# A new order of the first stage on all engines of an eight-core trunk kernel, with wider moving operands: 96 columns in the additions, 114 in the state products

## The chip, the cores and the metric

The kernel runs on the eight cores of one Trainium2 chip. Each core has a tensor engine (PE), a vector engine (DVE), a scalar engine (ACT), a GpSimd engine (POOL) and a sync engine (SP), which only issues transfers here. The engines run their own lists of instructions in order and meet at semaphores. Every core computes 64 of the 512 output rows. The metric is the device time of the slowest core in microseconds (us); less is better.

## What is computed

A trunk of two layers on 512 rows of 1024 features, with 16 meta rows ahead of them. Layer 0 mixes by a diagonal complex state-space recurrence with a gated linear unit, layer 1 by windowed attention; each is followed by a gated feed-forward network. The change lies in the mixer of layer 0 alone. It has 64 groups of 16 features, with 64 complex states each:

```python
    u = h.astype(jnp.float32).reshape(bsz, length, SSM_GROUPS, SSM_GROUP)
    dt = jnp.exp(log_dt.astype(jnp.float32))[:, None]
    lam_bar = jnp.exp(lam * dt)
    ...
    b_bar = ((lam_bar - 1.0) / lam)[..., None] * b_mat
    ...
    bu = jnp.einsum('blgp,gnp->blgn', u, b_bar)
    a_seq = jnp.broadcast_to(lam_bar[None, None], (1, length, SSM_GROUPS, SSM_STATE))
    _, states = lax.associative_scan(_linear_recurrence_combine, (a_seq, bu), axis=1)
    y = jnp.real(jnp.einsum('blgn,gpn->blgp', states, c_mat))
    y = y + d_skip.astype(jnp.float32).reshape(SSM_GROUPS, SSM_GROUP) * u
    g = jax.nn.gelu(y.reshape(bsz, length, D_MODEL)).astype(h.dtype)
    return (g @ w_glu_a) * jax.nn.sigmoid(g @ w_glu_b)
```

## The kernel before

Each core takes the rows that its output depends on, in chunks of 8 steps: 50 chunks of history and 18 of its own, so a group has C = 68 columns, of which CS = 67 are used. The 64 groups stand in 32 pairs and are worked through in 8 batches `b` of 4 pairs. After an opening part (exponents, angles, sums of squares for the norm) each batch goes through these steps:

- `power_rows(b)` on PE: 8 transposes of powers that ACT spread out in `spread_power(b)`, into PSUM banks 0 and 1.
- `make_injection(b)` on DVE: three products of those banks with `b_rows`, a 512 KB transfer by SP, into `inject`.
- `additions(b)` on PE: `inject` times the inputs `u_state`, 67 columns at a time. It is 32 matmuls in the code and 64 in the trace, since each float32 matmul shows there as two.
- `states(b)` on DVE: turn the sums by angles, scan over the chunks, turn back, write `state`. The angles come from POOL and ACT (`sum_angles`, `turn_part`, `double_sines`).
- `reads(b)` on POOL: five products and sums over `c_pair` that make `read`; `lags(b)` on PE multiplies it with `bbar_pair`, ACT copies the result to `k_lag`, and SP places it in `k_toep` with four transfers (`place_lags`).
- `outputs(b)` on PE: the state products (`state` by `read`, 36 columns) and the products of `k_toep` with the batch's own inputs (18 columns). ACT applies the gelu, SP stores the result to `y_dram` and brings it back as one tile of `glu_in` (`store_outputs`, `place_outputs`).

The inputs are multiplied by a gain (`gain_steps(i)`, on ACT for i = 0, 2, 3 and on POOL for i = 1) and by the inverse norm (`norm_steps(i)`, DVE) in four quarters; a quarter is two batches. `start_products` begins the products of the gated unit: five tiles of `glu_in` ahead of `outputs(7)`, two more behind it, the eighth tile last. From there on the rest of the kernel is one long run of weight products that SP feeds through a ring of 19 chunks of 1 MB.

What sets the order is the order in which the calls stand in each engine's block: before, one opening sequence and one loop over the batches on each engine, with waits on semaphores counted by batch. `inject`, `state` and the PSUM banks have two buffers, `read` has three.

## Time and profile before

| | us |
|---|---|
| median of 3 runs | 392.41 (391.37 to 392.62) |
| the profiled execution | 394.73 |
| its span, slowest core (core 0) | 393.0 |
| spans of cores 0 to 7 | 393.0, 381.8, 380.9, 390.1, 381.6, 391.2, 390.7, 378.6 |
| busy on core 0: PE, DVE, ACT, POOL | 345.0, 143.3, 93.6, 69.6 |
| chain that ended last on core 0, by engine | PE 74%, DVE 9%, POOL 7%, ACT 3%, DMA 3% |

The page's numbers are those of core 0. Its strip of the span shows two parts: until about 128 us DVE, ACT and POOL are busy beside PE, and PE is full in some slices only; after that PE alone is full up to the end. The granted clock of PE, which takes two levels, 2.4 GHz (1.00) and 1.2 GHz (0.50), is mixed in the first part and 1.00 in the weight products.

### The profile page before, as it was taken

How to read it: one execution, taken by the hardware profiler on the slowest of the kernel's cores; microseconds unless marked ns; L12 is line 12 of the kernel's file. 1: busy time of each engine (PE TensorE's matmuls, PEld its weight loads, DVE VectorE, ACT ScalarE, POOL GpSimd, SP SyncE). 2: the span in 40 equal slices, each digit the busy share in tenths (PEclk: the TensorE clock that was granted, in tenths of full speed). 3: DMA queues.
4: the chain of work that ended last, by engine and by line, in shares of the span. 5: the costliest groups of instructions: out<-in, count | busy, mean ns of one | idle time of the engine just before them, and what ended most of it. 6: DMA issues, size and time to landing. Idle time of an engine off the chain costs nothing.

```text
span 393.0 us, 7917 instructions; the slowest of 8 cores (378.6 to 393.0 us)
## 1 busy us (share of the span) xinstructions
PE 345.0 (88%) x3394; PEld 278.9 (71%) x3394; DVE 143.3 (36%) x390; ACT 93.6 (24%) x259; POOL 69.6 (18%) x67
## 2 busy tenths in 40 slices
PE   0976567859796999999999999999999988999993
PEld 0755467758696999999999999999777423333430
DVE  6898827967901122422222220000055312111103
ACT  2695594822011212100000000110204320000000
POOL 2199995766000000000000000000100000000000
PEclk9998886997988899999999999999999999999998
DMA  7998848987715999999999999986898079999700
GB/s 179 326 334 234 188 111 202 285 246 176 179 26 155 339 339 341 347 352 339 333 322 344 334 341 338 334 296 217 289 355 317 3 232 329 312 334 383 335 2 27
DMA packets 29523, 102.90 MB, mean 262 GB/s; under 512 B 11184, under 2 KB 16432, under 8 KB 18736
## 3 DMA queue, kind: packets, MB, share of 16 engines
q1 hardware_dynamic: 29488, 102.39, 81.0%
q8 instruction: 27, 0.44, 0.4%
q14 instruction: 8, 0.07, 0.0%
HBM read 97.34 MB, written 0.85 MB: 250 GB/s over the span
## 4 chain that ended last, share of the span: by engine, by line
PE 74%; DVE 9%; POOL 7%; issue 3%; ACT 3%; DMA 3%; ACTq 0%; DVEq 0%; POOLq 0%
PE banks L1218 40%; PE banks L1234 19%; PE banks L1156 2%; PE banks L1094 2%; POOL read L471 2%; PE banks L1113 2%; POOL read_t L468 2%; POOL read L467 2%; DMA glu_in<-y_dram 1%; PE banks L1134 1%; PE banks L1141 1%; PE banks L1256 1%; POOL cell_angle L438 1%; ACT u_flat L551 1%; PE banks L1391 1%
## 5 line engine op out<-in xcount | busy, mean ns | idle before, releaser
L1218 PE MATMUL banks<-x_in,ring 128*128 128x144 f32 x448 | 56.1, 286 | 0.0
L1218 PEld LDWEIGHTS banks<-x_in,ring 128*128 128x128 f32 x448 | 55.2, 190 | 1.0 <-issue 1.0
L1218 PE MATMUL banks<-x_in,more 128*128 128x144 f32 x320 | 39.5, 286 | 0.0
L1218 PEld LDWEIGHTS banks<-x_in,more 128*128 128x128 f32 x320 | 39.3, 190 | 0.0
L502 POOL TENSOR_TENSOR residual<-residual,vecs 128x512 f32<-128x512 f32 x1 | 1.0, 1042 | 184.9 <-ACT square L669 184.9
L1218 PE MATMUL banks<-a_in,more 128*128 128x144 f32 x256 | 31.5, 286 | 0.0
L1218 PEld LDWEIGHTS banks<-a_in,more 128*128 128x128 f32 x256 | 31.4, 190 | 0.0
L684 ACT ACTIVATE gate<-gate 128x144 f32<-128x144 f32 x22 | 7.1, 323 | 76.9 <-DVE gate L958 76.9
L1094 PE MATMUL banks<-u_flat,inject 128*64 128x67 f32 x512 | 21.0, 251 | 4.9 <-DVE inject L876 4.2
L1235 PE MATMUL banks<-ring,x_in 128*64 128x512 f32 x56 | 25.0, 595 | 0.0
L1234 PE MATMUL banks<-ring,x_in 128*64 128x512 f32 x56 | 25.0, 595 | 0.0
L1094 PEld LDWEIGHTS banks<-u_flat,inject 128*64 128x64 f32 x512 | 19.6, 163 | 6.3 <-DVE inject L876 5.0
L1113 PE MATMUL banks<-read,bbar_pair 128*16 128x128 f32 x256 | 12.3, 327 | 12.3 <-POOL read L471 6.4
L1234 PE MATMUL banks<-more,x_in 128*64 128x512 f32 (+1 forms) x56 | 21.8, 535 | 0.6 <-DVE x_in L1034 0.6
L1235 PE MATMUL banks<-more,x_in 128*64 128x512 f32 (+1 forms) x56 | 21.8, 535 | 0.0
L1218 PEld LDWEIGHTS banks<-glu_in,ring 128*128 128x128 f32 x160 | 21.2, 202 | 0.0
L1218 PE MATMUL banks<-glu_in,ring 128*128 128x144 f32 x160 | 21.2, 298 | 0.0
L471 POOL TENSOR_TENSOR read<-read,read_t 128x1024 f32<-128x1024 f32 x8 | 19.8, 2480 | 0.6
L467 POOL TENSOR_TENSOR read<-c_pair,powr 128x512 f32<-128x512 f32 x16 | 17.3, 1082 | 12.1 <-PE banks L1141 12.1
L960 DVE TENSOR_TENSOR up<-banks,rstd_row 128x144 f32<-128x144 f32 x22 | 6.7, 307 | 33.0 <-PE banks L1218 33.0
L1067 PE MATMUL banks<-squares,consts 128*128 128x272 f32 x32 | 10.1, 490 | 9.6 <-ACT squares L517 9.6
L1113 PEld LDWEIGHTS banks<-read,bbar_pair 128*16 128x16 f32 x256 | 8.4, 110 | 14.2 <-issue 6.9
(243 smaller groups left out, 568.7 us busy)
## 6 DMA issues: line engine op xcount, KB each, us to landing
ring<-in_weights SPq DMA_DIRECT2D x48, 1024.0 KB, 16.2
more<-in_weights SPq DMA_DIRECT2D x36, 1024.0 KB, 14.5
b_rows<-in_b_rows SPq DMA_DIRECT2D x8, 512.0 KB, 9.3
k_toep<-k_lag SPq DMA_DIRECT2D x32, 128.0 KB, 4.4
u_flat<-in_steps SPq DMA_DIRECT2D x4, 544.0 KB, 8.9
residual<-in_residual SPq DMA_DIRECT2D x1, 576.0 KB, 21.0
y_dram<-y_act SPq DMA_DIRECT2D x8, 72.0 KB, 5.4
glu_in<-y_dram SPq DMA_DIRECT2D x8, 72.0 KB, 5.7
```

Of the source, the lines that this page charges most:

```text
L467: TT(read[:, b % READS, :, i, 1:], c, power[:, 0].unsqueeze(3).to_broadcast(shape), ALU.mult)
L468: ins = TT(read_t[:, :, i], other, crossed.unsqueeze(3).to_broadcast(shape), ALU.mult)
L471: TT(table, table, read_t[:].rearrange("p r i t q -> p (r i) (t q)"), ALU.add).then_inc(read_ready, 1)
L684: nc.scalar.activation(gate[:, it % 3, :], gate[:, it % 3, :], ACT.Silu).then_inc(gate_ready, 1)
L960: TT(up[:, it % 3], bank(n + 1, all_cols(False)), rstd_row[:, 0:L], ALU.mult).then_inc(taken, 1)
L1067: ins = nc.tensor.matmul(banks[:, 5, 0:4 * C], same_step, squares[:, i % 2, g:g + 4, :].rearrange("p g c -> p (g c)"), start=i == 0 and g ...
L1094: ins = nc.tensor.matmul(part_of(banks[j * STATE:(j + 1) * STATE, 2 + 2 * (b % 2) + i], r_, CS), inject[:, b % 2, 2 * i + part, r_, j * ST ...
L1113: ins = nc.tensor.matmul(pair[:, :, :, j], bbar_pair[:, b % 2, i, r_, j * GROUP:(j + 1) * GROUP], read[:, b % READS, r_, i, 0:T], start=i ...
L1156: ins = nc.tensor.matmul(bank(n, wide_cols(False)), weight(n * KB + k), glu_in[:, k, :], start=k == 0, stop=k == KB - 1)
L1218: ins = nc.tensor.matmul(bank(n, cols), w, source(k), start=k == 0, stop=k == count - 1)
L1234: nc.tensor.matmul(o[0:CHUNK], first_tokens, first_weights, start=first, stop=last)
L1235: return nc.tensor.matmul(o[CHUNK:P], second_tokens, second_weights, start=first, stop=last)
```

## The change

Every engine gets a list of calls written out one by one in place of the opening sequence and the loop. Some code becomes a function so that it can be placed (`finish_angles`, `steps_rstd`, `lag_skips`, `states` on DVE; `negate_powers`, `negate_b`, `scale_vectors` on ACT), and the waits that the old order made needless are written into the functions. `y_stored` becomes two semaphores, one per buffer. The work of DVE, ACT and POOL is the same in kind and count, but for one more clear of 96 columns and a longer one on POOL.

On PE the moving operand of the additions grows from 67 to 96 columns and that of the state products from 36 to 114. The columns beyond the old ones are those that follow in memory: the next group's inputs or the next state block, and zeros behind the last ones, for which `u_flat` and `state` get 96 cleared columns. What they produce lands in columns that the next pair starts afresh or that nobody reads. Since an addition now reads into the next group, the last batch of a quarter also waits for the next quarter's norm: additions 1, 3 and 5 wait for `norm_steps` 1, 2 and 3.

```diff
-        u_flat = sb("u_flat", [P, GROUPS * C], scope=s5)
+        u_flat = sb("u_flat", [P, GROUPS * C + WIDE], scope=s5)
...
-        state = sb("state", [P, 2, 2 * GB * OUTS], scope=s5)
+        state = sb("state", [P, 2, 2 * GB * OUTS + WIDE], scope=s5)
...
-        def part_of(ap, n, count):
-            return ap[..., n * count:(n + 1) * count]
+        def wide(ap, first, count=WIDE):
+            return ap[..., first:first + count]
...
             load_b_rows(2)
+            load_chunk(EARLY_CHUNKS)
+            load_b_rows(3)
+            load_chunk(EARLY_CHUNKS + 1)
             place_lags(0)
-            load_b_rows(3)
+            load_b_rows(4)
             place_lags(1)
-            load_chunk(EARLY_CHUNKS)
-            for b in range(BATCHES):
-                if b + 4 < BATCHES:
-                    load_b_rows(b + 4)
-                store_outputs(b)
-                if b + 2 < BATCHES:
-                    place_lags(b + 2)
-                if EARLY_CHUNKS + 1 + b < FIRST_SLOTS:
-                    load_chunk(EARLY_CHUNKS + 1 + b)
-                place_outputs(b)
+            load_chunk(EARLY_CHUNKS + 2)
+            load_b_rows(5)
+            place_lags(2)
+            load_chunk(EARLY_CHUNKS + 3)
+            store_outputs(0)
+            place_lags(3)
+            load_b_rows(6)
+            load_chunk(EARLY_CHUNKS + 4)
+            store_outputs(1)
+            place_lags(4)
+            place_outputs(0)
+            store_outputs(2)
...
+            store_outputs(6)
+            load_chunk(EARLY_CHUNKS + 5)
+            place_outputs(5)
+            place_outputs(6)
+            store_outputs(7)
+            place_outputs(7)
...
+            nc.gpsimd.memset(u_flat[:, GROUPS * C:], 0.0)
             nc.gpsimd.memset(half_pi[:], math.pi / 2).then_inc(pads_cleared, 1)
-            pool.wait_ge(turn_angle_ready, 1)
+            gain_steps(1)
             sum_angles(0)
+            reads(0)
+            nc.gpsimd.memset(state[:], 0.0).then_inc(pads_cleared, 1)
             sum_angles(1)
-            pool.wait_ge(powers_ready, 1)
-            pool.wait_ge(c_scaled, 1)
-            reads(0)
-            gain_steps(1)
-            nc.gpsimd.memset(state[:], 0.0).then_inc(pads_cleared, 1)
+            sum_angles(2)
             double_sines(0)
-            sum_angles(2)
-            pool.wait_ge(c_scaled, 2)
             reads(1)
+            reads(2)
             sum_angles(3)
-            reads(2)
             double_sines(1)
-            for b in range(3, BATCHES):
-                reads(b)
-                if b - 1 < PARTS:
-                    double_sines(b - 1)
+            reads(3)
+            reads(4)
+            double_sines(2)
+            reads(5)
+            double_sines(3)
+            reads(6)
+            reads(7)
...
+            spread_power(0)
+            negate_powers()
+            read_starts(0)
+            gain_steps(0)
+            negate_b()
+            turn_part(0)
             spread_power(1)
-            turn_part(0)
             place_bbar(0)
-            act.wait_ge(c_scaled, 1)
-            read_starts(0)
             side(0)
+            spread_power(2)
+            place_bbar(1)
+            gain_steps(2)
+            spread_power(3)
+            read_starts(1)
             side(1)
-            place_bbar(1)
-            act.wait_ge(c_scaled, 2)
-            for b in range(1, READS):
-                read_starts(b)
             lags(0)
+            place_bbar(2)
             turn_part(1)
-            spread_power(2)
             lags(1)
-            place_bbar(2)
-            spread_power(3)
+            spread_power(4)
+            read_starts(2)
             turn_part(2)
             lags(2)
+            side(2)
+            place_bbar(3)
             turn_part(3)
+            read_starts(3)
             load_table(1, ACT.Gelu_apprx_tanh)
-            for b in range(BATCHES):
-                if b >= 1 and b + 3 < BATCHES:
-                    spread_power(b + 3)
-                if b + 2 < BATCHES:
-                    if b >= 1:
-                        place_bbar(b + 2)
-                        read_starts(b + 2)
-                    side(b + 2)
-                gelu(b)
-                if b >= 1 and b + 2 < BATCHES:
-                    lags(b + 2)
-                if b == 0:
-                    gain_steps(2)
-                    act.wait_ge(rest_loaded, 32)
-                    nc.scalar.mul(q_bias[:], vecs[:, VEC["b_q"]:VEC["b_q"] + KB], SCALE).then_inc(q_bias_ready, 1)
-                    nc.scalar.mul(neg_sink[:], sink[:], -1.0).then_inc(neg_sink_ready, 1)
-                if b == 2:
-                    gain_steps(3)
+            gelu(0)
+            spread_power(5)
+            read_starts(4)
+            lags(3)
+            side(3)
+            gelu(1)
+            place_bbar(4)
+            place_bbar(5)
+            side(4)
+            gain_steps(3)
+            scale_vectors()
...
+            scale_c(0, PB, c_first_t)
+            lag_skips()
+            finish_angles()
+            steps_rstd()
+            make_injection(0)
+            norm_steps(0)
+            dve.wait_ge(clock_kept, 1)
+            scale_c(PB, PAIRS, c_rest_t)
+            make_injection(1)
+            norm_steps(1)
+            make_injection(2)
+            states(0)
+            states(1)
+            make_injection(3)
+            norm_steps(2)
+            make_injection(4)
+            states(2)
+            states(3)
+            make_injection(5)
+            norm_steps(3)
+            states(4)
+            make_injection(6)
+            states(5)
+            make_injection(7)
+            states(6)
+            states(7)
...
-                                ins = nc.tensor.matmul(part_of(banks[j * STATE:(j + 1) * STATE, 2 + 2 * (b % 2) + i], r_, CS),
+                                ins = nc.tensor.matmul(wide(banks[j * STATE:(j + 1) * STATE, 2 + 2 * (b % 2) + i], r_ * CS),
                                                        inject[:, b % 2, 2 * i + part, r_, j * STATE:(j + 1) * STATE],
-                                                       u_state[:, b * GB + 2 * r_ + j, 0:CS], start=part == 0, stop=part == 1)
+                                                       wide(u_flat, (b * GB + 2 * r_ + j) * C), start=part == 0, stop=part == 1)
...
-                            nc.tensor.matmul(part_of(banks[rows, 6 + b % 2], r_, 2 * OUTS),
+                            nc.tensor.matmul(wide(banks[rows, 6 + b % 2], 2 * r_ * OUTS, WIDE + OUTS),
                                              read[:, b % READS, r_, i, 1:T + 1].rearrange("p t q -> p (t q)")[:, rows],
-                                             part_of(state[:, b % 2], i * PB + r_, 2 * OUTS), start=i == 0, stop=False)
+                                             wide(state[:, b % 2], (i * PB + r_) * 2 * OUTS, WIDE + OUTS), start=i == 0, stop=False)
...
             power_rows(0)
             keep_clock()
+            power_rows(1)
             additions(0)
-            power_rows(1)
             lags(0)
+            power_rows(2)
+            power_rows(3)
             additions(1)
             lags(1)
-            power_rows(2)
-            for b in range(BATCHES):
-                if b == BATCHES - 1:
-                    pe.wait_ge(k_copied, BATCHES)
-                    start_products(range(EARLY_PRODUCTS), range(EARLY_TILES))
-                outputs(b)
-                if b + 2 < BATCHES:
-                    lags(b + 2)
-                if b + 2 < BATCHES:
-                    additions(b + 2)
-                if b + 3 < BATCHES:
-                    power_rows(b + 3)
+            additions(2)
+            outputs(0)
+            lags(2)
+            power_rows(4)
+            outputs(1)
+            additions(3)
+            lags(3)
+            power_rows(5)
+            outputs(2)
+            lags(4)
+            additions(4)
+            outputs(3)
+            power_rows(6)
+            additions(5)
+            lags(5)
+            outputs(4)
+            power_rows(7)
+            lags(6)
+            additions(6)
+            outputs(5)
+            lags(7)
+            additions(7)
+            outputs(6)
+            pe.wait_ge(k_copied, BATCHES)
+            start_products(range(EARLY_PRODUCTS), range(EARLY_TILES))
+            outputs(7)
```

At the start of the stage, PE's list before: the sums of squares (L1067), the first `power_rows` (L1078), six products that keep the clock (L1163), the additions of batch 0 (L1094), then `power_rows(1)` and the lags (L1113, L1117).

```order
L1067 MATMUL banks<-squares,consts 128x272 x16
L1078 MATMUL banks<-consts,wide_power 128x128 x8
L1163 MATMUL banks<-consts 128x384 x6
L1094 MATMUL banks<-u_flat,inject 64x67 x32
L1078 MATMUL banks<-consts,wide_power 128x128 x8
L1113 MATMUL banks<-read,bbar_pair 16x128 x16
L1117 MATMUL banks<-d_lag,consts 16x32 x4
L1094 MATMUL banks<-u_flat,inject 64x67 x32
```

The same place on PE now:

```order
L1137 MATMUL banks<-squares,consts 128x272 x16
L1148 MATMUL banks<-consts,wide_power 128x128 x8
L1239 MATMUL banks<-consts 128x384 x6
L1148 MATMUL banks<-consts,wide_power 128x128 x8
L1168 MATMUL banks<-u_flat,inject 64x96 x32
L1189 MATMUL banks<-read,bbar_pair 16x128 x16
L1193 MATMUL banks<-d_lag,consts 16x32 x4
L1148 MATMUL banks<-consts,wide_power 128x128 x16
L1168 MATMUL banks<-u_flat,inject 64x96 x32
```

`power_rows(1)` now stands ahead of the first additions, and `power_rows` 2 and 3 ahead of the second.

On ACT, before, the third quarter's gain (L551, 16 instructions) stands behind the first gelu (L618), which follows the load of the gelu's table (L509), the last turn part's end (L568) and a side row (L597):

```order
L568 ACTIVATE half_sine<-half_sine 128x520
L509 ACT_TABLE_LOAD
L509 ACTIVATE table_loads<-ones 128x1
L597 COPY decay_row<-decay 128x4x64
L618 ACTIVATE y_act<-banks 128x144
L551 ACTIVATE u_flat<-u_flat,consts 128x68 x16
L657 ACTIVATE q_bias<-vecs 128x8
```

On ACT now, from the end of the first turn part (L595) to the first copy of lags (L641), with L572 the spreads of `spread_power`:

```order
L595 ACTIVATE half_sine<-half_sine 128x520
L572 COPY wide_power<-powr 128x512 x2
L614 COPY bbar_pair<-nat 64x8x16 x2
L625 COPY decay_row<-decay 128x4x64
L572 COPY wide_power<-powr 128x512 x2
L614 COPY bbar_pair<-nat 64x8x16 x2
L578 ACTIVATE u_flat<-u_flat,consts 128x68 x16
L572 COPY wide_power<-powr 128x512 x2
L632 COPY read<-c_pair 128x8x16
L625 COPY decay_row<-decay 128x4x64
L641 COPY k_lag<-banks 128x256
```

The third quarter's gain moved from behind the first gelu to ahead of the first copy of lags, and `spread_power(1)` moved from ahead of the first turn part to behind it.

## Rows read from the trace of the kernel before

**Rows 1.** Cores: span and mean granted clock, the slowest and the fastest core.

```profile
core 0: 393.0 us, clock 0.953
...
core 7: 378.6 us, clock 0.964
```

**Rows 2.** Timeline, core 0, PE: start, duration (us), what, count, idle before and releaser.

```profile
124.95 3.25 PE L1156 MATMUL banks<-glu_in,ring 128*128 128x144 f32 x12 [3.24 <-DMA glu_in<-y_dram]
127.99 21.18 PE L1218 MATMUL banks<-glu_in,ring 128*128 128x144 f32 x160
```

**Rows 3.** Timeline, core 7, PE, a pause and the products around outputs 7.

```profile
82.59 0.92 PE L1078 MATMUL banks<-consts,wide_power 128*128 128x128 f32 x7 [2.29 <-issue]
...
108.07 7.13 PE L1156 MATMUL banks<-glu_in,ring 128*128 128x144 f32 x56
```

**Rows 4.** Timeline, core 0, DVE, the starts of its steps.

```profile
19.81 0.45 DVE L856 TENSOR_REDUCE banks<-banks 128x68 f32<-128x272 f32 x1 [1.22 <-PE banks L1067]
...
24.84 0.68 DVE L874 TENSOR_TENSOR inject<-banks,b_rows 128x512 f32<-128x512 f32 x1
...
27.17 1.09 DVE L845 TENSOR_TENSOR banks<-c_pair,banks 128x896 f32<-128x896 f32 x1
...
30.34 0.42 DVE L890 TENSOR_TENSOR d_lag<-skip,consts 128x256 f32<-128x256 f32 x1
...
34.39 0.70 DVE L909 TENSOR_TENSOR zt<-banks,turn 128x536 f32<-128x536 f32 x1
...
39.30 1.29 DVE L881 TENSOR_TENSOR u_flat<-u_flat,rstd_steps 128x1088 f32<-128x1088 f32 x1
...
59.13 2.06 DVE L881 TENSOR_TENSOR u_flat<-u_flat,rstd_steps 128x1088 f32<-128x1088 f32 x1 [2.88 <-ACT u_flat L551]
...
108.61 0.23 DVE L926 SCALAR_TENSOR_TENSOR state<-banks,zt 64x72 f32<-64x72 f32 x1
```

**Rows 5.** Groups by form, core 0, DVE, 30 to 110 us: busy, mean ns | idle before.

```profile
L874 DVE TENSOR_TENSOR inject<-banks,b_rows 128x512 f32<-128x512 f32 x7 | 4.8, 692 | 15.1 <-PE banks L1078 15.0
```

**Rows 6.** The same group on core 7.

```profile
L874 DVE TENSOR_TENSOR inject<-banks,b_rows 128x512 f32<-128x512 f32 x7 | 4.8, 692 | 7.3 <-PE banks L1078 7.2
```

**Rows 7.** Timeline, core 0, ACT, steps of the opening and one gain.

```profile
22.95 1.12 ACT L545 COPY wide_power<-powr 128x512 f32<-128x512 f32 x2
...
27.55 0.59 ACT L586 COPY bbar_pair<-nat 64x128 f32<-64x128 f32 x2
...
55.13 3.97 ACT L551 ACTIVATE u_flat<-u_flat,consts 128x68 f32<-128x68 f32 x16
```

**Rows 8.** Timeline, core 0, PE, steps of several batches and one pause.

```profile
39.50 1.09 PE L1078 MATMUL banks<-consts,wide_power 128*128 128x128 f32 x8
40.52 0.43 PE L1134 MATMUL banks<-state,read 128*64 128x36 f32 x8
...
41.02 0.41 PE L1134 MATMUL banks<-state,read 128*64 128x36 f32 x8
...
49.17 3.59 PE L1094 MATMUL banks<-u_flat,inject 128*64 128x67 f32 x64
...
77.90 1.09 PE L1113 MATMUL banks<-read,bbar_pair 128*16 128x128 f32 x32
...
78.98 2.09 PE L1094 MATMUL banks<-u_flat,inject 128*64 128x67 f32 x64
...
85.63 0.92 PE L1078 MATMUL banks<-consts,wide_power 128*128 128x128 f32 x7 [4.31 <-issue]
```

**Rows 9.** Stretches, core 0: length, PE busy (count), granted clock, DMA share, GB/s.

```profile
44.00:46.00 2.00, 0.00 (x0) 0.88 0.80 137
...
48.00:50.00 2.00, 2.00 (x46) 0.50 0.86 227
...
70.00:72.00 2.00, 2.00 (x62) 1.00 1.09 273
```

**Rows 10.** Timeline, core 0, POOL, the last step of one `reads`.

```profile
60.12 3.31 POOL L471 TENSOR_TENSOR read<-read,read_t 128x1024 f32<-128x1024 f32 x1
```

134 lines of the change are left out of this document (86 added, 48 removed).

## The prediction, made before the changed kernel ran

> **What bounds the kernel now.** I read the cores first [rows 1]: the slowest takes 393.0 us, the fastest 378.6, both in one execution. The PE timelines say where those 14.4 us arise. On core 0 the products that open the gated unit end at 127.99 [rows 2], so 393.0 - 128.0 = 265.0 are left; on core 7 they end at 108.07 + 7.13 = 115.2 [rows 3], which leaves 263.4. The rest is one row of weight products on PE and equal within 1.6 us. So the time is the end of the first stage plus about 264, and the change is in the first stage only.
>
> Within it I followed DVE [rows 4]. From 30.34 on it has nothing but injections, norms and states. An injection takes 27.17 - 24.84 = 2.33, states take 39.30 - 34.39 = 4.91, a norm 1.29. Seven injections, eight states and three norms are 16.3 + 39.3 + 3.9 = 59.5 us, so DVE alone could be through at 89.8. It ends at 108.8. The 19 us between are idle time: 15.1 ahead of injections, waiting for `power_rows` [rows 5], 2.88 ahead of the third quarter's norm, waiting for the gain on ACT, and 0.77 by which that norm took 2.06 in place of 1.29 [rows 4], and 0.42 for `lag_skips`. On core 7 the wait ahead of injections is 7.3 [rows 6]. So DVE is near its floor on a quiet core already, and what can be won is its idle time: about 10 us on a quiet core, about 18 on a disturbed one.
>
> PE has two paces. At the full level the 64 matmuls of one additions take 2.09, at the low level 3.59 [rows 8], and the granted clock is 0.50 in one stretch where PE was full and 1.00 in another [rows 9]. The low stretch came right after one in which PE had nothing to do.
>
> **The change part by part.** The sum goes along DVE, from 30.34.
>
> Opening. `lag_skips` (0.42) moves ahead of the norm's root, and `finish_angles` behind the first `scale_c`; both now stand where DVE was idle for 1.22 [rows 4], so they cost nothing. Should the cover be too short, the root starts later by tenths. POOL's quarter gain moves ahead of the first angles, when POOL waits; if it holds DVE up there it costs at most 2.1 (the longest POOL step, 3.31 [rows 10], less those 1.22), and the idle time under (a) would hide most of that. Injection 0 and norm 0 change places: same sum. Line start 30.34, and 59.5 of work: 89.8.
>
> (a) Idle ahead of injection 2. ACT spreads the powers for `power_rows(1)` behind the first turn part now. That part ended at 27.55 behind a spread of 1.12 [rows 7]; without the spread and with one short copy ahead it ends near 26.8, the spread near 27.9. PE then has `power_rows(1)` 1.02 (40.52 - 39.50), additions, lags 1.08 (78.98 - 77.90) and `power_rows(2)` 1.02 [rows 8]. Additions of 96 columns scale from the rows: 2.09 x 96/67 = 2.99, low 3.59 x 96/67 = 5.14. At the full level injection 2 can start at 27.9 + 6.1 = 34.0; with all steps at the low level (the others doubled) at 27.9 + 11.4 = 39.3. DVE is there at 30.34 + 2.33 + 1.29 = 34.0. Between 0 and 5.3, I take the middle, 2.7: PE has some 3 us of nothing just before, which led to the low level elsewhere [rows 9], and the row of additions that is nearest in kind lies at either level.
>
> (b) The waits of 15.1 and 2.88. The third gain, 3.97 on ACT [rows 7], moves from behind the first gelu to the time of injection 2; the spread for `power_rows(3)` stands behind it, and its cover is states 0 and 1, 9.8 us on DVE before injection 3 wants it. `power_rows(b)` stands earlier in PE's list for every batch, so these waits go. What is late next is PE itself. Per batch it has `power_rows` 1.02, additions 2.99, lags 1.08 and outputs. Four pairs of outputs took 4 x 0.50 (41.02 - 40.52) = 2.0. Eight matmuls of 67 columns take 2.09/8 = 0.26, of 114 columns 0.44; they took half of 0.50, so outputs grow by 4 x 0.19 to 2.8. That is 7.9 a batch on PE against 2.33 + 4.91 + 0.48 = 7.7 on DVE. Both are full now: 8 x 0.2 = 1.6, and some 0.4 where additions 7 stand behind lags 7; I take 2.0, from 0 (all overlaps) to 4 (every handover late by half a us). The new waits of additions 1, 3 and 5 for the next quarter's norm are behind that norm on DVE by one injection or more.
>
> (c) Norms beside POOL. The norm that met a POOL step took 0.77 longer [rows 4], and the POOL step of that time 3.31 [rows 10]. All three later norms now fall into `reads`. The first is in idle time, two are on the line: 2 x 0.77 = 1.5, from 0 to 2.3. By the Trainium skill, "SBUF — State Buffer", Who interferes with whom, a DVE instruction with two SBUF inputs and a GpSimd one that reads SBUF lock each other out for a whole instruction; waits as long as the 3.31 row would make it 6.6 in place of 1.5, and the time 382, still inside what I forecast.
>
> (d) PE's pauses without a releaser: 4.31 on core 0 [rows 8], 2.29 on core 7 [rows 3], at the same matmul of a `power_rows`. Before, part of it was beside DVE's work; with PE full it counts whole. Between 0 and 4.3 I take 2.3, the quiet core's, because SP's list has fewer 1 MB chunks in that part now. By the Trainium skill, "Runtime: NRT & Kernel Launch", Instruction fetch mechanics, code comes in blocks and crossing one is mostly hidden; if these pauses are that, the rule says 0 and the time 375, while the rows show otherwise.
>
> DVE then ends at 89.8 + 2.7 + 2.0 + 1.5 + 2.3 = 98.3. States 7 run beside PE, which from the start of states 7 has outputs 6 (2.8), 40 matmuls of early products at 7.13/56 (5.1), outputs 7 (2.8) and the other 56 (7.1) [rows 3]: 17.8 - 4.9 = 12.9 behind DVE's end, 111.2. The last tile's way through memory made PE wait 3.24 on core 0 [rows 2] and not at all on core 7. SP now issues a chunk of weights just ahead of it. For the slowest core I take half, 1.6, from 0 to 3.2: 112.8.
>
> With the rest of core 0, 265.0, the span is 377.8. The execution profiled took 394.73 for a span of 393.0, so 1.7 come on top: 379.5. The median of the runs, 392.4, is 2.3 below the profiled execution; less these 2.3 it is **377.2 us**, which I predict. With all terms at their low ends it would be 10 less, with all at the high ends 9 more.
>
> **The rivals.**
>
> *Four cores fall back again (faster, but less).* Before, cores lay 14.4 apart [rows 1]. Against a repeat: PE is fuller and its operands longer, so there are fewer idle stretches with a low one behind them [rows 9]. For it: the pauses under (d) have nothing to do with the operands. My sum holds 2.3 + 1.6 of the 14.4 already; the other 10.5 come on top: 388.
>
> *The wider operands are paid in full (no change).* If DVE's idle time only changes its place, the columns cost 0.9 + 0.8 a batch, 13 in all, on top of 377.2: 390. For it: both engines are full, and PE's list has no slack left. Against: with PE at 7.9 a batch against DVE's 7.7 only the difference can show.
>
> *The low level lasts (slower).* At the low level a batch costs PE 2.0 + 5.1 + 2.2 + 5.6 = 14.9, so every us of it puts PE 0.47 us behind. The forecast is 15 below the median, so 32 us at the low level beyond (a) are the point from which it is slower. Core 0's mean clock of 0.953 [rows 1] is 2 x 0.047 x 393 = 37 us at the low level in the whole run, core 7's 27. A stage in which DVE and PE wait for each other at every handover would keep it: 45 us give 377.2 + 21 = 398. For it: longer operands cost most at that level. Against: from about 60 us on PE has no idle time in this order.
>
> **How the numbers follow.** Chances: forecast (367 to 386) 0.58, four slow cores (388) 0.20, operands paid in full (390) 0.11, low level lasting (398) 0.11. The range leaves out the last, a part of the third and the lowest corner of the forecast: 369 to 391. What a measurement of this kernel can tell from no change is about 0.3%, 1.2 us. Faster: 0.58 + 0.20 + 0.04 = 0.82; same 0.05 and slower 0.02 from the third, which spreads around the median; slower 0.11 + 0.02 = 0.13.
>
> **What would show it.** After: DVE's idle time ahead of injections falls from 15.1 to about 5, the 2.88 ahead of the norm is gone, one idle piece of 0 to 5 stands ahead of injection 2, DVE's last state is near 98, the opening products end near 113 and the rest is 264 to 265. Additions take near 3.0 and outputs near 2.8. The spans of the cores lie closer than 14 us. I am wrong if `power_rows` still holds up DVE by 10 us, if PE shows long low stretches behind 60 us, or if the rest of the kernel is no longer 264.

## The result, and the profile after

The ratio to the kernel before is 0.9854, 95% interval [0.9812, 0.9897]: 392.5 x 0.9854 = 386.8 us against the 377.2 predicted. (This ratio and those below leave out executions in which some cores ran longer at a lower granted clock; the median over all four, 388.8, holds two of them.) The profiled execution took 386.18 for a span of 384.3. So 1.5% were won where 3.9% had been forecast: the direction came, and less than half of the size.

The cores after, all eight (span, mean granted clock; before, [rows 1]):

```profile
core 0: 376.6 us, clock 0.980
core 1: 384.1 us, clock 0.973
core 2: 379.5 us, clock 0.981
core 3: 375.4 us, clock 0.983
core 4: 382.9 us, clock 0.974
core 5: 374.6 us, clock 0.983
core 6: 384.3 us, clock 0.971
core 7: 377.5 us, clock 0.983
```

The reader is to see two groups. Cores 0, 3, 5 and 7 take 374.6 to 377.5, which is the forecast (span 377.8) or better. Cores 1, 4 and 6 are 5 to 10 us behind, at a lower clock; core 2 lies between. One late core sets the time.

DVE on core 6, the slowest (timeline: start, duration, what, count, idle time before and what ended it; the answer to [rows 4]):

```profile
31.59 0.69 DVE L926 TENSOR_TENSOR inject<-banks,b_rows 128x512 f32<-128x512 f32 x1
...
39.07 0.69 DVE L926 TENSOR_TENSOR inject<-banks,b_rows 128x512 f32<-128x512 f32 x1 [3.73 <-DMA b_rows<-in_b_rows]
...
48.67 0.71 DVE L959 TENSOR_TENSOR zt<-banks,turn 128x536 f32<-128x536 f32 x1 [2.39 <-PE banks L1168]
...
65.28 0.72 DVE L959 TENSOR_TENSOR zt<-banks,turn 128x536 f32<-128x536 f32 x1 [0.81 <-ACT decay_row L625]
...
81.11 0.69 DVE L926 TENSOR_TENSOR inject<-banks,b_rows 128x512 f32<-128x512 f32 x1 [1.61 <-PE banks L1148]
...
84.54 0.72 DVE L959 TENSOR_TENSOR zt<-banks,turn 128x536 f32<-128x536 f32 x1 [1.00 <-PE banks L1168]
...
93.77 0.72 DVE L959 TENSOR_TENSOR zt<-banks,turn 128x536 f32<-128x536 f32 x1 [1.62 <-PE banks L1168]
...
100.12 0.72 DVE L959 TENSOR_TENSOR zt<-banks,turn 128x536 f32<-128x536 f32 x1 [1.45 <-PE banks L1168]
...
104.77 0.23 DVE L976 SCALAR_TENSOR_TENSOR state<-banks,zt 64x72 f32<-64x72 f32 x1
```

And its groups of states and of injections, from 30 to 110 us, which answer to [rows 5] and [rows 6]:

```profile
L959 DVE TENSOR_TENSOR zt<-banks,turn 128x536 f32<-128x536 f32 x8 | 5.7, 712 | 7.3 <-PE banks L1168 6.5 <-ACT decay_row L625 0.8
...
L926 DVE TENSOR_TENSOR inject<-banks,b_rows 128x512 f32<-128x512 f32 x7 | 4.8, 691 | 5.8 <-DMA b_rows<-in_b_rows 3.7 <-PE banks L1148 1.9
```

The states' group on core 5, the fastest:

```profile
L959 DVE TENSOR_TENSOR zt<-banks,turn 128x536 f32<-128x536 f32 x8 | 5.7, 712 | 5.3 <-PE banks L1168 3.8 <-ACT decay_row L625 1.4
```

The 15.1 us of waiting for `power_rows` [rows 5] are down to 1.9, and the 2.88 ahead of a norm are gone: the order did what it was for. But new pieces stand there: 3.73 for the transfer of the rows of `B` (`b_rows`), 2.39 and others ahead of states, 0.81 for a side row. The waits ahead of states are there on the fastest core too, 5.3 in all.

PE on core 6: additions, a pause with what follows it, the end of the stage; then the pause's place and the end on core 5, the fastest:

```profile
70.63 2.86 PE L1168 MATMUL banks<-u_flat,inject 128*64 128x96 f32 x64
...
77.97 0.36 PE L1217 MATMUL banks<-u_flat,k_toep 128*64 128x18 f32 x5 [2.76 <-issue]
...
79.11 1.97 PE L1148 MATMUL banks<-consts,wide_power 128*128 128x128 f32 x8
81.01 3.31 PE L1168 MATMUL banks<-u_flat,inject 128*64 128x96 f32 x64
...
111.80 9.07 PE L1232 MATMUL banks<-glu_in,ring 128*128 128x144 f32 x56 [1.64 <-DMA glu_in<-y_dram]
120.70 1.51 PE L1308 MATMUL banks<-glu_in,ring 128*128 128x144 f32 x11
```

```profile
72.53 0.35 PE L1217 MATMUL banks<-u_flat,k_toep 128*64 128x18 f32 x5 [0.24 <-issue]
...
110.95 1.27 PE L1308 MATMUL banks<-glu_in,ring 128*128 128x144 f32 x9
```

Additions take 2.86 at the full level (2.99 predicted), outputs four pairs of 0.63, 2.5 (2.8 predicted). The same outputs pause 2.76 on core 6 and 0.24 on core 5. Behind the long pause `power_rows` take 1.97 and the additions 3.31: PE is at its low level again. The products that open the gated unit end at 120.70 on core 6 and at 110.95 on core 5; what is left is 263.6 on both. So all of the difference arises before 121 us, as before.

SP's list on core 6 shows what is being moved at those times:

```profile
27.32 0.33 SPq L350 DMA_DIRECT2D b_rows<-in_b_rows  x1
...
68.90 1.31 SPq L360 DMA_DIRECT2D ring<-in_weights  x1
...
103.16 0.45 SPq L360 DMA_DIRECT2D ring<-in_weights  x1
```

The rows of the third batch are issued at 27.32 behind four chunks of weights and the residual, and DVE gets them at 39.07, 11.8 later. A chunk of 1 MB is issued at 68.90, into the time of the pause, and another at 103.16, ahead of the last tiles.

What ends the pause stands in the DMA queues. From 75.4 to 76.4 us core 6 has, beside the transfers (queue, kind: packets, MB, share of the 16 DMA engines):

```profile
q8 instruction: 1, 0.02, 5.5%
```

It is one packet of instructions, 16,384 bytes; from 67.8 to 75.4 and from 76.4 to 78 that queue has none. The pause runs from 75.2 to 78.0 and the packet lands at 76.3. On all six cores that pause over 1 us at this place, PE goes on 1.3 to 1.6 us behind such a landing, so I take the queue for that of PE's program. On core 5 the packet lands at 71.1, ahead of its place at 72.3. The pause of 4.31 in [rows 8] ends 1.4 behind a landing as well.

### The profile page after: what moved, and what is told of

Read it like the earlier page. It is cut to its first block, busy times and chain, and to the rows that moved or that the text cites. A ratio compares the mean times of both kernels' runs of the same rounds, so it can differ in the third digit from the quotient of the medians.

```text
span 384.3 us, 7935 instructions; the slowest of 8 cores (374.6 to 384.3 us)
## 1 busy us (share of the span) xinstructions
PE 349.0 (91%) x3394; PEld 284.3 (74%) x3394; DVE 145.3 (38%) x390; ACT 93.2 (24%) x259; POOL 70.9 (18%) x68
## 4 chain that ended last, share of the span: by engine, by line
PE 78%; DVE 10%; DMA 8%; issue 2%; SPq 1%; ACT 0%; DVEq 0%; ACTq 0%
PE banks L1308 41%; PE banks L1324 19%; PE banks L1168 4%; DMA b_rows<-in_b_rows 3%; PE banks L1232 2%; PE banks L1210 2%; DMA glu_in<-y_dram 2%; DMA k_toep<-k_lag 2%; PE banks L1148 1%; PE banks L1217 1%; PE banks L1346 1%; PE banks L1189 1%; PE banks L1481 1%; DVE inject L928 1%; DMA lam<-in_lam 1%
## 5 line engine op out<-in xcount | busy, mean ns | idle before, releaser
L1168 PE MATMUL banks<-u_flat,inject 128*64 128x96 f32 x512 | 27.0, 272 | 0.0
L1168 PEld LDWEIGHTS banks<-u_flat,inject 128*64 128x64 f32 x512 | 25.5, 157 | 1.2 <-issue 1.0
L1148 PE MATMUL banks<-consts,wide_power 128*128 128x128 f32 x64 | 11.3, 334 | 9.7 <-ACT wide_power L572 5.2
L1210 PE MATMUL banks<-state,read 128*64 128x114 f32 x256 | 19.1, 269 | 0.7 <-issue 0.6
L1308 PE MATMUL banks<-glu_in,ring 128*128 128x144 f32 x160 | 19.8, 286 | 0.0
L1308 PEld LDWEIGHTS banks<-glu_in,ring 128*128 128x128 f32 x160 | 19.7, 190 | 0.0
L497 POOL TENSOR_TENSOR read<-read,read_t 128x1024 f32<-128x1024 f32 x8 | 19.0, 2369 | 0.6
```

What stands on the lines that cost most here:

```text
L497: TT(table, table, read_t[:].rearrange("p r i t q -> p (r i) (t q)"), ALU.add).then_inc(read_ready, 1)
L1148: ins = nc.tensor.transpose(banks[:, i, r_ * P:(r_ + 1) * P], wide_power[:, i, r_].rearrange("p q t -> p (q t)"), ident)
L1168: ins = nc.tensor.matmul(wide(banks[j * STATE:(j + 1) * STATE, 2 + 2 * (b % 2) + i], r_ * CS), inject[:, b % 2, 2 * i + part, r_, j * STAT ...
L1210: nc.tensor.matmul(wide(banks[rows, 6 + b % 2], 2 * r_ * OUTS, WIDE + OUTS), read[:, b % READS, r_, i, 1:T + 1].rearrange("p t q -> p (t q ...
L1308: ins = nc.tensor.matmul(bank(n, cols), w, source(k), start=k == 0, stop=k == count - 1)
```

## The experiments

All ratios are to the kernel before, with their 95% intervals; the changed kernel has 0.9854 [0.9812, 0.9897]. Line numbers in a variant differ from the changed kernel's by up to three. My theory after the result was that transfers of weights inside the stage throw single cores back. The rivals: the wide columns are a price, the pauses belong to their places in the program, PE's own pace through its program makes them.

**Order and columns apart.** The order alone, with the old widths:

```diff
-  wide(u_flat, (b * GB + 2 * r_ + j) * C)
+  wide(u_flat, (b * GB + 2 * r_ + j) * C, CS)
...
-  wide(state[:, b % 2], (i * PB + r_) * 2 * OUTS, WIDE + OUTS)
+  wide(state[:, b % 2], (i * PB + r_) * 2 * OUTS, 2 * OUTS)
```

> The changed kernel with the additions back at 67 columns and the state products back at 36; the new order, its waits and its DMA list stay. Theory A (the order brings the gain, the columns are a price on PE): PE needs 1.02 + 2.09 + 1.08 + 2.0 = 6.2 us a batch in place of 7.6, less than DVE's 7.7, so the late handovers on DVE between 81 and 100 us (1.3 to 1.9 each) shrink by 1 us each and the time is 2 to 5 us below the changed kernel: 382 to 384, ratio to the kernel before 0.973 to 0.980. Rival B (the columns of zeros keep the clock up): PE has more idle time, the granted clock between 50 and 100 us falls below 0.90 on most cores, additions at the low level take 3.6 again, and the time is 2 to 8 us above the changed kernel: 389 to 395, ratio 0.99 to 1.01.

Measured: 0.9765 [0.9718, 0.9811]. Both theories saw something true. A stretch on core 1 (length, PE busy (count), granted clock, DMA share, GB/s) and a pause on core 6:

```profile
60.00:70.00 10.00, 8.78 (x131) 0.55 0.80 180
```

```profile
75.02 0.51 PE L1217 MATMUL banks<-u_flat,k_toep 128*64 128x18 f32 x5 [4.09 <-issue]
```

The clock does fall without the columns, to 0.55 here from 60 to 70 us, where every core of the changed kernel had 1.00, and the kernel is still 0.9% (3.5 us) faster, the two intervals just not touching. In this order the columns cost more than the clock they keep.

The columns alone, in the old order:

```diff
-  part_of(banks[...], r_, CS), ..., u_state[:, b * GB + 2 * r_ + j, 0:CS]
+  count = CS if b % 2 and r_ == PB - 1 and j else WIDE
+  wide(banks[...], r_ * CS, count), ..., wide(u_flat, (b * GB + 2 * r_ + j) * C, count)
...
-  part_of(state[:, b % 2], i * PB + r_, 2 * OUTS)
+  wide(state[:, b % 2], (i * PB + r_) * 2 * OUTS, WIDE + OUTS)
```

> The kernel before in its old order, with 96 columns in the additions (67 remain in the last pair of each odd batch, so that no new wait is needed) and 114 in the state products. Theory A (columns are a price on PE, hidden where DVE waits for something else): additions 2.9 at the full level, outputs 2.6, no stretch of the low level shorter by more than a few us, the time 0 to 6 us above the kernel before: ratio 1.00 to 1.015. Rival B (the columns keep the clock up): the stretches at 0.50 between 46 and 50 us go, the cores lie closer together, and the time is 2 to 6 us below the kernel before: ratio 0.985 to 0.995.

Measured: 0.9937 [0.9894, 0.9980], so here they gain 0.6%. Core 0: its injections, as in [rows 5], and the stretch from 100 to 110 us:

```profile
L874 DVE TENSOR_TENSOR inject<-banks,b_rows 128x512 f32<-128x512 f32 x7 | 4.8, 692 | 16.7 <-PE banks L1078 16.7
```

```profile
100.00:110.00 10.00, 7.90 (x181) 1.00 0.77 183
```

The wait for `power_rows` stays (16.7 against 15.1), so all that was won of it is the order's. The clock from 100 to 110 is 1.00; the kernel before had 0.85 there. By the ratio, rival B is right for the old order and theory A for the new one. (The line numbers are those of the kernel before.)

**The third batch's rows.** They are loaded behind two chunks in place of four and the residual; the four go later, three chunks around 50 to 57 us:

```diff
-  for i in range(EARLY_CHUNKS): load_chunk(i)
-  sp.dma_start(residual[:], residual_in)
+  for i in range(2): load_chunk(i)
   load_b_rows(2)
-  load_chunk(EARLY_CHUNKS)
+  load_chunk(2)
   load_b_rows(3)
-  load_chunk(EARLY_CHUNKS + 1)
+  load_chunk(3)
+  sp.dma_start(residual[:], residual_in)
   place_lags(0)
   load_b_rows(4)
+  load_chunk(EARLY_CHUNKS)
   place_lags(1)
-  load_chunk(EARLY_CHUNKS + 2)
+  load_chunk(EARLY_CHUNKS + 1)
   load_b_rows(5)
+  load_chunk(EARLY_CHUNKS + 2)
```

> The changed kernel with the rows of the third batch (b_rows 2) no longer queued behind four chunks of 1 MB and the residual: only two chunks stand ahead of them, the others and the residual behind. Theory C (the 2.2 to 4.8 us of DVE idle ahead of injection 2 are the landing of that transfer, 11 us after its issue at 27.3): the landing falls to 3 to 6 us, the idle time to 1 or less or to what PE's power_rows then set (1 to 2), the time to 2 to 3 us below the changed kernel, ratio 0.977 to 0.981. Rival (the chain of the spread on ACT and power_rows on PE ends just as late, as the prediction had it): the wait changes its releaser to power_rows and is shorter by less than 1 us, ratio 0.983 to 0.987.

Measured: 0.9854 [0.9810, 0.9898], no gain. DVE and PE on core 1:

```profile
36.98 0.69 DVE L928 TENSOR_TENSOR inject<-banks,b_rows 128x512 f32<-128x512 f32 x1 [2.16 <-PE banks L1150]
...
67.20 0.72 DVE L961 TENSOR_TENSOR zt<-banks,turn 128x536 f32<-128x536 f32 x1 [6.17 <-ACT decay_row L627]
```

```profile
64.38 1.26 PE L1191 MATMUL banks<-read,bbar_pair 128*16 128x128 f32 x19 [3.35 <-issue]
```

The releaser ahead of injection 2 is now `power_rows`, at 1.7 to 2.6 on the eight cores instead of 2.2 to 4.8: the chain that the prediction named stands right behind the transfer, 1 us earlier. What was won came back as a new wait: with three chunks moved to 50 to 57 us, PE pauses 3.35 in the lags of batch 3, ACT copies those lags late, the side row stands behind the copy in ACT's list, and DVE waits 6.17 for it. On the eight cores this wait is 0.8 to 6.2, against 0.6 to 2.5 in the changed kernel.

**The chunk at the pause.** Moved behind the last tile's placing, alone:

```diff
   load_b_rows(6)
-  load_chunk(EARLY_CHUNKS + 4)
   store_outputs(1)
...
   place_outputs(7)
+  load_chunk(EARLY_CHUNKS + 4)
```

> The changed kernel with the 1 MB chunk that it issues at 67 to 69 us moved behind the last tile's placing, at 113. Theory D (PE's pause without a releaser at the outputs of batch 3, 0.2 to 3.3 us, is its own instructions coming in behind that chunk): the pause is 0.6 or less on all cores, the low level that follows it on the cores with a long pause (additions 3.3 to 4 in place of 2.86) goes, the slowest cores' early stage ends 3 to 5 us sooner, the time is 3 to 5 us below the changed kernel: 381 to 383, ratio 0.970 to 0.978. Rival (the pause belongs to the place in the program, whatever else moves): it stays 1 to 3 us on half of the cores and the ratio stays within 0.983 to 0.988.

Measured: 0.9743 [0.9703, 0.9783]. The pause at the outputs of batch 3, 1.0 to 3.25 on six cores of the changed kernel, is left on core 4 alone, a little above the 0.6 expected:

```profile
73.31 0.36 PE L1216 MATMUL banks<-u_flat,k_toep 128*64 128x18 f32 x5 [0.76 <-issue]
```

Seven cores keep the granted clock at 1.00 from 50 to 100 us, and DVE ends between 97.9 and 101.6 (98.8 to 106.1 in the changed kernel). One transfer of 1 MB, moved, is worth 1.1%, 4.4 us: the largest gain here from one line moved. The forecast held 2.3 us for such a pause.

With the chunk at 103 us moved as well:

```diff
-  load_chunk(EARLY_CHUNKS + 5)
   place_outputs(5)
...
   place_outputs(7)
   load_chunk(EARLY_CHUNKS + 4)
+  load_chunk(EARLY_CHUNKS + 5)
```

> The changed kernel with two chunks of 1 MB moved behind the last tile's placing: the one issued at 67 to 69 us, as in the run with that one alone (ratio 0.9743), and the one issued at 103, just ahead of the placing of the last three tiles. Theory E (the last tiles' waits on PE, 0 to 3.6 us a core, are the placing queued behind that second chunk): they fall to 0.5 or less on all cores, the slowest core's opening products end 1 to 2 us sooner, ratio 0.969 to 0.972. Rival (the way through memory, store and placing, takes 8 us by itself and the products come just too soon): waits of 1 to 3 us stay on half of the cores, ratio 0.973 to 0.977.

Measured: 0.9698 [0.9652, 0.9745]. Five cores have no wait for the last tile (the 56 products of core 6 take 7.13 in one piece); three still have one, up to 1.97 on core 0:

```profile
111.19 2.07 PE L1231 MATMUL banks<-glu_in,ring 128*128 128x144 f32 x12 [1.97 <-DMA glu_in<-y_dram]
```

The step is smaller than the intervals, so the ratio does not part the theories. The rows say that the chunk was part of the wait and not all of it.

On top of that, `additions` ahead of `lags` in batches 6 and 7:

```diff
-  lags(6); additions(6); outputs(5); lags(7); additions(7); outputs(6)
+  additions(6); lags(6); outputs(5); additions(7); lags(7); outputs(6)
```

> As the run with both chunks late, and on PE the additions of batches 6 and 7 ahead of the lags of their batches. Theory F (DVE's idle 1.3 to 1.9 us ahead of states 6 and again ahead of states 7 is the lags, 1.1 us, standing ahead of the additions): each falls by 0.9 to 1.1, DVE ends 2 us sooner and the ratio is 0.964 to 0.968. Rival (PE is full there, so what is moved ahead only pushes the outputs and their way through memory back): DVE ends 2 us sooner, the products end as before, ratio 0.969 to 0.975.

Measured: 0.9746 [0.9701, 0.9792]. Of the two handovers of DVE (0.9 to 2.0 without the swap, two on seven cores) one is left on every core, of 0.9 to 2.1. DVE ends about 1 us sooner, PE starts the early products where it did (95.2 to 98.3; 94.8 to 97.7 without the swap). The rival holds: PE is the bound at that end.

**The chunk at the next place.** As a cross-check the chunk of 68 us was not taken out but issued a little later, at 72 to 75 us:

```diff
-  load_chunk(EARLY_CHUNKS + 4)
   store_outputs(1)
   place_lags(4)
   place_outputs(0)
+  load_chunk(EARLY_CHUNKS + 4)
```

> The changed kernel with the chunk that it issues at 67 to 69 us issued one or two steps of SP's list later, behind the placing of the first tile, at 74 to 77 us. Theory D (PE comes to places 64 of its own matmul instructions apart where it needs more of its program, and waits there if a chunk is in flight): the pause at the outputs of batch 3 (72 to 78 us) falls to 0.8 or less, and the next place, 64 instructions on, at the lags of batch 5 or the outputs of batch 4 (79 to 83 us), where the changed kernel pauses 0.4 to 0.6, pauses 1.5 to 4 on half of the cores or more; ratio 0.975 to 0.988. Rival (the pause belongs to the outputs of batch 3, or only the number of chunks in the stage counts): no pause over 1 us at the later place, or 1 to 3 us still at the old one.

Measured: 0.9750 [0.9709, 0.9792]. Core 6, PE, with the stretch between its two pauses (length, then busy time and count of PE, the weight loads, DVE, ACT and POOL, clock, DMA share, GB/s):

```profile
73.41 0.35 PE L1217 MATMUL banks<-u_flat,k_toep 128*64 128x18 f32 x5 [0.77 <-issue]
...
82.65 0.31 PE L1193 MATMUL banks<-d_lag,consts 128*16 128x32 f32 x7 [3.42 <-issue]
```

```profile
73.40:82.60 9.20, 5.82 (x126) 5.28 (x126) 8.96 (x19) 2.10 (x6) 9.12 (x7) 0.96 0.91 205
```

On core 6 the long pause moved to the next place, 3.42; between the two lie 126 matmuls and 126 weight loads. On the other six both are 0.5 us or less, so the expectation of half of the cores missed. Core 4 has 2.21 at the old place:

```profile
74.92 0.43 PE L1217 MATMUL banks<-u_flat,k_toep 128*64 128x18 f32 x5 [2.21 <-issue]
```

```profile
73.80 0.70 SPq L360 DMA_DIRECT2D ring<-in_weights  x1
```

This pause began at 72.7, ahead of the issue of the chunk at 73.80; lag tables and a tile had just been issued. So a chunk in flight is one way to a long pause and not the only one. What decides whether a core meets it is not shown.

**Few transfers.** Chunks 5 to 9 behind the last tile, the residual and chunks 2 to 4 at 27 to 43 us, with the swap:

```diff
+  load_b_rows(2); load_chunk(2); load_b_rows(3); load_chunk(3)
+  sp.dma_start(residual[:], residual_in)
+  place_lags(0); load_b_rows(4); load_chunk(EARLY_CHUNKS); place_lags(1)
...
   place_outputs(7)
+  for i in range(EARLY_CHUNKS + 1, FIRST_SLOTS): load_chunk(i)
```

> As the run with both chunks late and the additions swapped, and three more chunks behind the last tile's placing; of the first four chunks two are issued ahead of the rows of the third batch, two and the residual behind. Theory G (transfers of 1 MB in this stage hold up the rows of the third batch, the lag tables and PE's instructions): the idle time ahead of injection 2 is 1 to 2 in place of 2 to 4, the wait for the side row 0.8 or less on all cores, no pause of PE over 1 us between 55 and 85 us, DVE's last state on all cores between 94 and 98, the cores within 4 us of each other, ratio 0.955 to 0.963. Rival (moved transfers are missed later, when the products ask for their weights): the first stage ends as early, but the rest grows from 263.5 by 2 us or more, ratio 0.965 to 0.975.

Measured: 0.9750 [0.9693, 0.9806]. Six cores are at 373.4 to 375.5, core 1 at 378.8, and core 3, at 381.0, sets the time. DVE and ACT there:

```profile
64.66 0.72 DVE L957 TENSOR_TENSOR zt<-banks,turn 128x536 f32<-128x536 f32 x1 [3.65 <-ACT decay_row L623]
```

```profile
63.89 0.37 ACT L639 COPY k_lag<-banks 128x256 f32<-128x256 f32 x1 [3.19 <-PE banks L1191]
```

The chain is that of the run with the rows early: lags late on PE, their copy on ACT, the side row behind it. Cores 1 and 3 also wait 2.3 and 2.1 for the last tile, with no chunk issued ahead of it. What comes behind the opening products did not grow (264.3 on this core), so the rival is out.

The same with narrow operands (the first diff on top):

> As the run with few chunks in the first stage, with 67 columns in the additions and 36 in the state products. Theory A (the columns are a price): 0.8 a batch less on PE, the ratio 0.005 to 0.01 below the same kernel with the wide operands. Rival B (with the pauses gone the wide operands hold the granted clock at 1.00 from 50 us on, and the narrow ones don't): the clock falls to 0.6 to 0.9 in stretches between 50 and 120 us, and the ratio is the same or up to 0.01 above the wide one's.

Measured: 0.9693 [0.9632, 0.9753], lower by 0.006 with intervals that overlap; the clock falls to 0.66 to 0.86 in stretches of 10 us behind 50 us on all cores. This pair does not decide between the two.

Three steps moved on top of few transfers, without the swap:

```diff
-  turn_part(0); spread_power(1)
+  spread_power(1); turn_part(0)
...
-  lags(2); side(2)
+  side(2); lags(2)
...
-  lags(3); side(3)
+  side(3); lags(3)
...
-  lags(0); power_rows(2); power_rows(3)
+  power_rows(2); lags(0); power_rows(3)
```

> As the run with few chunks (wide operands, lags ahead of additions in batches 6 and 7 as in the change), and three steps moved: on ACT the second spread of powers ahead of the first turn part, and the side rows of batches 2 and 3 ahead of the lags of the same batch; on PE the third power_rows ahead of the first lags. Theory H (the idle 2 us ahead of injection 2 are the chain spread, power_rows, additions, lags, power_rows with PE at the low level; the side-row wait of up to 3.7 us is ACT waiting for lags that a pause of PE holds up): the idle time ahead of injection 2 is 0.5 or less, no wait for the side row over 0.5, the slowest core 2 to 4 us shorter than in the run with few chunks, ratio 0.962 to 0.969. Rival (PE is the bound from 50 us on, so DVE only waits later): idle time moves to the handovers behind 50 us, ratio 0.970 to 0.975.

Measured: 0.9692 [0.9663, 0.9721]. The waits ahead of injection 2 and for side rows are under 0.3 on all cores. Cores 0, 3, 4 and 6 take 371.7 to 373.4, the others 378 to 379. On core 1, PE and DVE:

```profile
46.51 0.41 PE L1166 MATMUL banks<-u_flat,inject 128*64 128x96 f32 x5 [1.49 <-issue]
...
48.37 1.03 PE L1208 MATMUL banks<-state,read 128*64 128x114 f32 x8 [1.45 <-DMA k_toep<-k_lag]
```

```profile
55.90 0.69 DVE L924 TENSOR_TENSOR inject<-banks,b_rows 128x512 f32<-128x512 f32 x1 [5.10 <-PE banks L1146]
```

PE pauses 1.49 and then waits 1.45 for a lag table that went out between the residual, the rows and a chunk; the granted clock is 0.50 from 48 to 54 us (state products 1.03 a group in place of 0.6), and DVE waits 5.10 for the `power_rows` behind. On core 0 the same pause is 0.84, PE does not wait right behind it, and the clock stays at 1.00. The four late cores also wait 1.9 to 2.2 for the last tile; what holds it up there is not shown. Narrow throughout, and narrow in batches 0, 1, 6 and 7 only (`CS if b in (0, 1, 6, 7) else WIDE`):

> As the wide version of this call, with 67 columns in the additions and 36 in the state products. Theory A (columns are a price): ratio 0.004 to 0.008 below the wide version. Rival B (the clock): stretches of 0.6 to 0.9 on most cores between 50 and 120 us, single cores 5 us behind, and the ratio equal or up to 0.005 above the wide version.

> As the wide version of this call, with narrow operands in batches 0, 1, 6 and 7 and wide ones in batches 2 to 5. If the columns are worth having only where PE would otherwise stand idle (50 to 85 us), this keeps the granted clock at 1.00 there and saves 4 x 1.5 us of PE at the two ends, of which 2 to 3 stand on the path: ratio 0.004 to 0.008 below the wide version and not above the narrow one. If the clock at the two ends needs them too, it falls below 0.9 behind 85 us and the ratio equals the wide version's.

Measured: 0.9663 [0.9618, 0.9708] and 0.9688 [0.9654, 0.9723]: no difference from wide that can be told. Pauses at the outputs of batch 3, which the wide form has on no core, came back: 1.6 to 2.2 on three cores of the mixed one and 1.75 and 1.85 on two of the narrow one. The last chunk had been issued at 42 to 43 us. On core 0 of the mixed form, PE and, from 70.3 to 71.4 us, its program's queue:

```profile
72.74 0.36 PE L1215 MATMUL banks<-u_flat,k_toep 128*64 128x18 f32 x5 [2.23 <-issue]
```

```profile
q8 instruction: 1, 0.02, 5.3%
```

It is the same kind of pause, ending 1.4 behind the landing, without a transfer of weights.

**No weights between 34 us and the last tile.** The residual moves behind the first two chunks, chunks 2 and 3 go at 27 us, chunk 4 behind the last tile:

```diff
   for i in range(2): load_chunk(i)
+  sp.dma_start(residual[:], residual_in)
   load_b_rows(2)
   load_chunk(2)
+  load_chunk(3)
   load_b_rows(3)
-  load_chunk(3)
-  sp.dma_start(residual[:], residual_in)
   place_lags(0)
   load_b_rows(4)
-  load_chunk(EARLY_CHUNKS)
...
-  for i in range(EARLY_CHUNKS + 1, FIRST_SLOTS): load_chunk(i)
+  for i in range(EARLY_CHUNKS, FIRST_SLOTS): load_chunk(i)
```

> As the wide run with three steps moved, and the last chunk and the residual that were still issued between 34 and 43 us are moved too: the residual behind the first two chunks, chunks 2 and 3 at 27 us, chunk 4 behind the last tile's placing. Theory I (weight transfers among the lag tables and PE's instructions are what throws single cores back): no core waits more than 1 us for the lag tables or over 1 us in a pause, no stretch at the low level behind 45 us, all cores between 370 and 374, ratio 0.952 to 0.960. Rival (PE's pauses come from its own pace through the program, or the lag tables' own many small packets): two or more cores are again 5 us behind, ratio 0.964 to 0.970.

Measured: 0.9574 [0.9536, 0.9612], 4.3% below the kernel before and below the changed one. The fastest and the slowest core, then PE on core 0 with the step of POOL that ends just ahead of its first line:

```profile
core 4: 371.6 us, clock 0.985
core 5: 372.7 us, clock 0.991
```

```profile
63.89 1.09 PE L1186 MATMUL banks<-read,bbar_pair 128*16 128x128 f32 x32 [1.66 <-issue]
...
70.06 0.35 PE L1214 MATMUL banks<-u_flat,k_toep 128*64 128x18 f32 x5 [0.51 <-issue]
```

```profile
61.32 2.36 POOL L494 TENSOR_TENSOR read<-read,read_t 128x1024 f32<-128x1024 f32 x1
```

All eight lie within 1.1 us. Against the wide run before it (0.9692) this is a change of transfers alone, and the four cores that were 6 us behind are there. The idle time of 1.66 to 1.93 at the lags of batch 4, on all cores, is none of PE's program: on all eight PE starts 0.2 us behind the end of POOL's `reads(4)`, 61.32 + 2.36 = 63.68 on core 0, and the last packet of its program landed 2.4 us or more before. The view names no releaser, but `lags` wait for `read`. At the outputs of batch 3 nothing over 0.51 is left. The narrow and the mixed form:

> The same with 67 and 36 columns. If transfers are the whole cause, no pause over 1 us here either, and the ratio is at or below the wide one's. If PE's own pace is (shorter matmuls use the program up faster), pauses of 1 to 2 us stay on several cores, at the places 64 matmul instructions apart, where the wide version has none, and the granted clock falls to 0.7 to 0.9 in stretches; ratio the same as the wide one's or up to 0.01 above it.

> The same with narrow operands in batches 0, 1, 6 and 7. Transfers the whole cause: no pause over 1 us, ratio 0.003 to 0.006 below the wide one's. PE's pace: pauses of 1 to 2 us on some cores at the outputs of batch 3, ratio equal to the wide one's.

Measured: 0.9564 [0.9510, 0.9618] and 0.9587 [0.9550, 0.9623]. By these ratios the columns neither cost nor gain what can be measured once the transfers are out of the way. The mixed form has the wide one's pauses, place by place (0.8 or less at the outputs of batch 3), and not the 0.003 to 0.006 that it was to gain. For the narrow form the transfers are not shown to be the whole cause. Its ratio rests on three executions of seven, 374.2 to 376.4 us; three others took 382 to 384, where all six of the wide form lie between 374.2 and 377.9. Its trace is of one of 384.05: five cores pause 1.2 to 1.6 at the outputs of batch 3, and the clock is 0.52 to 0.66 from 50 to 60 us on all eight. Core 6:

```profile
71.43 0.51 PE L1214 MATMUL banks<-u_flat,k_toep 128*64 128x18 f32 x5 [1.59 <-issue]
```

These are the signs that the rival, PE's own pace, had named. One such execution does not decide, so the rival stays open for narrow operands.

## Why the prediction was wrong

The idle time that was to go, and that the rest stays: right. The waits of 15.1 and 2.88 went, the rest is 263.6 (265.0), additions and outputs take what was worked out within 0.3 (2.86 and 2.5 against 2.99 and 2.8).

The opening, "they cost nothing": missed by 0.7 to 1.3. Injection 1 was to start at 30.34 [rows 4]; it starts at 31.1 on core 5 and at 31.59 on core 6.

(a), 2.7 ahead of injection 2: the size was near (2.2 to 4.8), the cause was not, on seven of the eight cores. I followed ACT and PE and left out SP, whose list has the rows behind 4.7 MB. In the order before, DVE came to injection 2 behind the norm of 39.30 [rows 4], at 40.6; now it comes at 39.07 - 3.73 = 35.3, and the landing, hidden before, shows. The run with the rows early shows both links.

(b), 2.0 for handovers between PE and DVE: this is the step that failed, above its own upper end of 4. On core 6 the waits ahead of states that have nothing to do with the pause are 2.39 + 0.81 + 1.62 + 1.45 = 6.3; on core 5 they are 5.3, and no core has less than 4.6. I compared the engines' sums for a batch, 7.9 on PE against 7.7 on DVE, and let only the difference show. PE took less than that, 1.02 + 2.86 + 1.08 + 2.5 = 7.5, and DVE waited all the same: at a handover it waits for steps one behind the other in PE's list. With `additions` ahead of `lags` one of the two late handovers went, about 1 us; what makes up the others was not tested.

(d), 2.3 for PE's pauses: on core 6 DVE waits 1.61 + 1.00 + 0.30 = 2.9 behind the pause, on core 1 4.3, on core 5 nothing. The size was near for the late cores, the reason was wrong. I took the quiet core's pause "because SP's list has fewer 1 MB chunks in that part now". One chunk is enough. It is issued at 67 to 69 us, just ahead of the outputs of batch 3, and I did not set SP's list against PE's. Nor did I count what a pause brings: the low level behind it, which took 0.9 on `power_rows` and 0.45 on one additions of core 6.

By the Trainium skill, "Runtime: NRT & Kernel Launch", Instruction fetch mechanics, an engine's program comes in blocks of 256 instructions over a DMA queue of its own. The 126 matmuls and 126 weight loads between two pauses agree with that spacing, and the packets of 16,384 bytes on a queue of their own with the rest. The page has the crossing mostly hidden; here it took from nothing to 4.3 us [rows 8], so the measurement decides. That the packet comes late because it stands among the chunk's packets is argued from the run that moved the chunk.

(c), 1.5 for norms beside POOL: 1.0 on core 6, 0.4 on core 5 (three norms at 1.62 and 1.42 on average, against 1.29). The longest norm took 2.17, so the waits of a whole POOL step that would have made it 6.6 did not come.

The tail, 12.9 + 1.6: 15.7 on core 6, 12.1 on core 5. The wait for the last tiles is real on five cores, and on core 6 the clock behind it is 0.50 from 113 to 115 us, so that 56 products take 9.07 in place of 7.1.

Added up for core 6, about: 1.3 too little for the opening, 1.0 in (a), 4.3 in (b), 0.6 in (d), 0.5 too much in (c), 1.2 too little for the tail, 1.4 too much for the rest, which gives the 6.5 by which the span is off. The other 3.1 of the 9.6 lie behind the span, 2.9 of them in the last step of the sum: I took off 2.3 because the profiled execution of the kernel before was that much above the median, and this one came out 0.6 below the time of its ratio. On core 5 errors of both signs cancel, so that its span is near the forecast is luck.

Of the rivals, "four cores fall back again" (388) comes nearest: three cores fell back, by 5 to 10 us, and the spans lie 9.7 apart in place of 14.4. That its price fits is in part chance, since it stood on 377.2 and 2.9 of the miss have nothing to do with the cores. Its reason, that the pauses have nothing to do with the operands, holds in part: with the old widths seven cores pause 1.2 to 4.1 at the outputs of batch 3 in this order, but with few transfers the narrow and the mixed form pause there and the wide one does not. "Operands paid in full" is out: the columns cost 3.5 us here, not 13.

What stays open: what makes PE's program late on some cores of the narrow and mixed forms without a chunk in flight, which core meets a chunk, and why the late cores wait for the last tile.

## What to carry to other kernels

When a change lets an engine run earlier, put the DMA queue's list beside the engines' lists too: a transfer that was early enough before can be the next thing that is late. Keep large prefetches out of a stage whose steps wait for small transfers, or put them where nothing is waited for; here this, with three small steps of the order, was worth 2.8%, more than the change itself. Two engines whose sums for a batch are equal still wait for each other at each handover, so follow the steps in their order. And sum for the slowest core: a stall that one core in three meets counts whole.

## What the runs showed of the hardware that I had not expected

PE stops inside a step, with no releaser named, at places 126 matmuls and 126 weight loads apart where this was counted, before the change and in the variants, for 0.2 to 4.3 us, and goes on 1.1 to 1.7 us behind the landing of a packet of its program. Moving a 1 MB transfer away from such a place, by 40 us, left 0.76 of up to 3.25 there. Idle time "issue" at the start of a step can be another thing: at the lags of batch 4 it was POOL. Two stalls of 1.5 us close together on PE cost DVE 5, since PE went on at its low level (1.2 in place of 2.4 GHz). And the same wide columns gained 0.6% in one order, cost 0.9% in another and did nothing that can be told in a third.
